# Hybrid decoder step: 128-column softmax rows, later constant loads, convolution taps ahead of the b unit

### What is the reference?

```python
def decoder_layer(x, p, ...):
    h = rmsnorm(x, g_mix_norm)
    q, k, v, b_gate, c_gate, hc = split(h @ w_in)         # D 1024; q 8x64, k and v 2x64, b c h 512 each
    q = rope(rmsnorm(q, g_q)); k = rope(rmsnorm(k, g_k))
    u = c_gate * hc
    # scores over the previous and the own block of 128 keys, window 128, one sink per head
    m = max(max(s), sink); e = exp(s - m)
    o_attn = (e / (sum(e) + exp(sink - m))) @ v
    o_conv = b_gate * (w0*u[t-2] + w1*u[t-1] + w2*u[t])
    x = x + concat(rmsnorm(o_attn), rmsnorm(o_conv)) @ w_o
    x = x + square(relu(rmsnorm(x) @ w_up)) @ w_down      # 4096 wide
    return x + sigmoid(rmsnorm(x) @ w_ple_gate) * (p @ w_ple)
```

### What was edited?

- Of the score columns, ScalarE copies the previous block's 128 out of PSUM (prev0 to prev3, new) and VectorE overwrites those with k <= q by the own block's (copy_predicated). Maximum, exponential and scaling then work on 128 columns a head instead of 256, and 8 transposes are made instead of 16. VectorE takes each transposed tile out of PSUM twice, times a 0/1 mask, into the two operands of the value matmul; before, ScalarE copied them.
- The constants are issued behind the fourth weight pair (pair 3 in the code, which counts the k and v weights as pair 0) instead of pair 1, the attention constants behind pair 4 instead of pair 2.
- VectorE computes the three convolution taps before it waits for the b unit; GpSimd multiplies them by the norm (conv_r), and VectorE multiplies b straight out of PSUM by that. Before, VectorE took b to SBUF and GpSimd made the product.
- Two activations on one column load ScalarE's tables for Exp and Sqrt ahead. The squares of the attention output are summed on GpSimd, and many steps stand at other units.

```diff
 SCORE_BANKS = (B6, B7, B4, B5)
 
 
-PE_AT = {"norm0": ("v", 0, 2), "sums_k": ("q", 1), "vt": ("q", 2), "sums_q": ("h", 0), "scores": ("c", 1),
-         "pt": ("b", 3), "pv": ("oc", 0), "norma": ("oc", 5), "normc": ("p", 7),
+PE_AT = {"norm0": ("v", 0, 2), "sums_k": ("q", 3), "vt": ("c", 0), "sums_q": ("h", 0), "scores": ("h", 1),
+         "pt": ("c", 3), "pv": ("b", 3), "normc": ("p", 7), "norma": ("oc", 2),
          "norm1": ("up", 2), "norm2": ("gt", 1, 0)}
 
-SIDE_AT = {"norm0": ("k", 0), "norm_k": ("q", 2), "vt": ("q", 3), "gain_q": ("c", 0), "rope_k": ("q", 3), "norm_q": ("b", 0),
-           "rope_q": ("h", 0), "mask_s": ("c", 3), "mask0": ("h", 1), "mask1": ("b", 1), "mask2": ("c", 2), "probs0": ("c", 2),
-           "mask3": ("h", 2), "probs1": ("h", 2), "probs2": ("b", 2), "probs3": ("h", 3), "probs_s": ("b", 3),
-           "pt": ("p", 4), "pv": ("oc", 1), "mix_a": ("oc", 3), "norma": ("oa", 0), "normc": ("oc", 0),
+SIDE_AT = {"norm0": ("k", 0), "norm_k": ("c", 0), "rope_k": ("c", 0), "gain_q": ("c", 0), "vt": ("h", 0), "norm_q": ("b", 0),
+           "rope_q": ("b", 0), "prev0": ("h", 1), "prev1": ("h", 1), "prev2": ("h", 1), "prev3": ("h", 1),
+           "mask0": ("b", 1), "mask1": ("b", 1), "mask2": ("c", 2), "mask3": ("h", 2), "probs0": ("h", 2), "probs1": ("h", 2),
+           "mask_s": ("b", 2), "probs2": ("b", 2), "probs3": ("b", 2), "roots": ("c", 3), "probs_s": ("c", 3),
+           "pt": ("h", 3), "pv": ("p", 4), "mix_a": ("oc", 0), "normc": ("oc", 0), "norma": ("oc", 3),
            "norm1": ("dn", 0), "norm2": ("gt", 0)}
 
 
...
-        s_m = place("s_m", [P, QT, 2, 2 * WIN])
+        s_m = place("s_m", [P, QT, 2, WIN])
...
+        def by_side(bank):
+
+            return banks[:, bank, :].rearrange("p (e s k) -> p e s k", e=2, s=2)
+
...
-            small = {1: [(const_in[:, :], "const", const_landed)],
-                     2: [(attn_in[:, :], "attn", attn_landed), (smp_in[:, :], "smp", attn_landed)],
+            small = {3: [(const_in[:, :], "const", const_landed)],
+                     4: [(attn_in[:, :], "attn", attn_landed), (smp_in[:, :], "smp", attn_landed)],
...
                 if name == "pt":
-                    pe.wait_ge(masked, QT)
+                    pe.wait_ge(merged, QT)
                     for j in range(QT):
                         pe.wait_ge(p_made, j + 1)
                         i, g = divmod(j, NKV)
-                        for s, b in enumerate(SCORE_BANKS[2 * g:2 * g + 2]):
-                            for e_ in range(2):
-                                m = 2 * i + e_
-                                e = pe.transpose(banks[:, b, m * P:(m + 1) * P], s_m[:, j, e_, s * WIN:(s + 1) * WIN], ident)
-                            if i:
-                                e.then_inc(p_t_full, 1)
+                        for e_ in range(2):
+                            m = 2 * i + e_
+                            e = pe.transpose(banks[:, SCORE_BANKS[2 + g], m * P:(m + 1) * P], s_m[:, j, e_, :], ident)
+                        if i:
+                            e.then_inc(p_t_full, 1)
...
                 if name == "pv":
-                    pe.wait_ge(p_t_made, QT)
-                    for s in range(2):
-                        for g in range(NKV):
+                    for g in range(NKV):
+                        pe.wait_ge(p_t_made, g + 1)
+                        for s in range(2):
...
                 if name == "norma":
-                    pe.wait_ge(o_summed, 1)
-                    pe.wait_ge(p_t_made, 3)
+                    pe.wait_ge(o_summed, 2)
+                    pe.wait_ge(p_t_made, 1)
                     pe.matmul(banks[:, B4, 0:NM], ones[:, :], o_sum[:, :], start=True, stop=True).then_inc(norma_full, 1)
                 if name == "normc":
                     pe.wait_ge(oc_summed, CT - 1)
-                    pe.wait_ge(p_t_made, 2)
...
+                    act.activation(root[:, 0:1], eps[:, 0:1], ACT.Exp)
...
+                if name in ("prev0", "prev1", "prev2", "prev3"):
+                    j = int(name[-1])
+                    act.wait_ge(score_full, j + 1)
+                    act.activation(s_m[:, j, :, :], by_side(SCORE_BANKS[j])[:, :, 0, :], ACT.Identity, bias=none_prev)\
+                        .then_inc(prev_made, 1)
...
-                if name == "pt":
-                    for i in range(QT):
-                        act.wait_ge(p_t_full, i + 1)
-                        act.activation(p_t[:, i // 2, i % 2, :], banks[:, SCORE_BANKS[i], :], ACT.Copy).then_inc(p_t_made, 1)
...
+                if name == "roots":
+                    act.activation(root[:, 0:1], eps[:, 0:1], ACT.Sqrt)
...
                 if kind == "b":
-                    act.wait_ge(oc_made, 2 * n + 2)
+                    wait_taken(act, "b", n)
...
+                if name == "mix_a":
+                    pool.wait_ge(o_squared, 1)
+                    pool.tensor_tensor(o_sq[:, 0:2, :], o_sq[:, 0:2, :], o_sq[:, 2:4, :], ALU.add).then_inc(o_summed, 1)
+                    pool.wait_ge(o_summed, 1)
+                    pool.tensor_tensor(o_sum[:, :], o_sq[:, 0, :], o_sq[:, 1, :], ALU.add).then_inc(o_summed, 1)
...
                 if kind == "b":
                     pool.wait_ge(conv_made, n + 1)
-                    wait_taken(pool, "b", n)
-                    pool.tensor_tensor(oc[:, n, 0:OWN], conv[:, 2, 0:OWN], b_z[:, n % 2, 0:OWN], ALU.mult).then_inc(oc_made, 1)
-                    pool.tensor_tensor(oc[:, n, OWN:NM], conv[:, 2, 2 + OWN:NC], b_z[:, n % 2, OWN:NM], ALU.mult)\
-                        .then_inc(oc_made, 1)
+                    if n == 0:
+                        pool.wait_ge(rstd0_made, 1)
+                    if n >= 2:
+                        wait_taken(pool, "b", n - 2)
+                    pool.tensor_tensor(conv_r[:, n % 2, 0:OWN], conv[:, 2, 0:OWN], rstd0[:, HALO:HALO + OWN], ALU.mult)\
+                        .then_inc(conv_scaled, 1)
+                    pool.tensor_tensor(conv_r[:, n % 2, OWN:NM], conv[:, 2, 2 + OWN:NC], rstd0[:, HALO + OWN:T], ALU.mult)\
+                        .then_inc(conv_scaled, 1)
...
                 if name in ("mask0", "mask1", "mask2", "mask3"):
                     j = int(name[-1])
                     pair = slice(2 * j, 2 * j + 2)
-                    dve.wait_ge(score_full, j + 1)
-                    dve.tensor_tensor(s_m[:, j, :, :], banks[:, SCORE_BANKS[j], :].rearrange("p (e k) -> p e k", e=2),
-                                      mask[:, None, :].broadcast_to([P, 2, 2 * WIN]), ALU.add).then_inc(masked, 1)
-                    dve.wait_ge(masked, j + 1)
+                    dve.wait_ge(prev_made, j + 1)
+                    dve.copy_predicated(s_m[:, j, :, :], is_own.bitcast(mybir.dt.int32)[:, None, :].broadcast_to([P, 2, WIN]),
+                                        by_side(SCORE_BANKS[j])[:, :, 1, :]).then_inc(merged, 1)
+                    dve.wait_ge(merged, j + 1)
                     dve.tensor_reduce(stat[:, mx, pair], s_m[:, j, :, :], AX, ALU.max).then_inc(max_step, 1)
...
                 if name == "pt":
+                    for g in range(NKV):
+                        dve.wait_ge(p_t_full, g + 1)
+                        for s, kept in enumerate((prev_t, own_t)):
+                            e = dve.tensor_tensor(by_tile(p_t[:, g, s, :], slice(0, QT * P)),
+                                                  by_tile(banks[:, SCORE_BANKS[2 + g], :], slice(0, QT * P)),
+                                                  kept[:, None, :].broadcast_to([P, QT, P]), ALU.mult)
+                        e.then_inc(p_t_made, 1)
...
+                if kind == "b":
+                    tap = [vec[:, V_CW + CT * i + n:V_CW + CT * i + n + 1] for i in range(3)]
+                    dve.wait_ge(u_made, 2 * n + 3)
+                    if n:
+                        dve.wait_ge(conv_scaled, 2 * n)
+                    dve.tensor_scalar(conv[:, 0, :], u[:, n, 0:NC], tap[0], None, ALU.mult).then_inc(tap_done, 1)
+                    dve.wait_ge(tap_done, 2 * n + 1)
+                    dve.scalar_tensor_tensor(conv[:, 1, :], u[:, n, 1:NC + 1], tap[1], conv[:, 0, :], ALU.mult, ALU.add)\
+                        .then_inc(tap_done, 1)
+                    dve.wait_ge(tap_done, 2 * n + 2)
+                    dve.scalar_tensor_tensor(conv[:, 2, :], u[:, n, 2:NC + 2], tap[2], conv[:, 1, :], ALU.mult, ALU.add)\
+                        .then_inc(conv_made, 1)
                 dve.wait_ge(seg_done, UNIT_DONE[kind, n])
...
                 if kind == "b":
-                    if n:
-                        dve.wait_ge(oc_made, 2 * n)
-                    dve.tensor_tensor(b_z[:, n % 2, :], out, rstd0[:, MAIN], ALU.mult).then_inc(free, 1)
-                    tap = [vec[:, V_CW + CT * i + n:V_CW + CT * i + n + 1] for i in range(3)]
-                    dve.wait_ge(u_made, 2 * n + 3)
-                    dve.tensor_scalar(conv[:, 0, :], u[:, n, 0:NC], tap[0], None, ALU.mult).then_inc(tap_done, 1)
```

(31 more changed lines are left out.)

### What did one profiled run look like?

How to read it: one execution, slowest core, us unless ns; L and a number is a source line. 1 busy time by engine, 2 the same in 40 slices (tenths; PEclk the granted TensorE clock), 3 DMA queues, 4 the chain that set the end, 5 groups by cost and what they waited for, 6 DMA issues and landing times.

```text
span 209.9 us, 4097 instructions; the slowest of 8 cores (208.3 to 209.9 us)
## 1 busy us (share of the span) xinstructions
PE 201.4 (96%) x1711; PEld 196.0 (93%) x1711; DVE 78.2 (37%) x248; ACT 36.5 (17%) x92; POOL 26.2 (12%) x68
## 2 busy tenths in 40 slices
PE   8789979999989999999999999999999999999993
PEld 8768969899959999999999999999999999999993
DVE  0365736698736762333333333401110111011553
ACT  2321010649581230000000000000000000000421
POOL 0000131122403571000000000000110110111000
PEclk9999999999999999999999999999999999999999
DMA  6799999999999999999999999999999950000011
GB/s 143 227 322 312 341 315 333 329 343 334 336 334 337 332 337 306 350 336 334 345 320 347 331 343 326 332 325 336 326 339 322 301 200 5 0 0 3 13 52 40
DMA packets 10626, 55.67 MB, mean 265 GB/s; under 512 B 1216, under 2 KB 2640, under 8 KB 4464
## 3 DMA queue, kind: packets, MB, share of 16 engines
q1 hardware_dynamic: 10464, 55.26, 80.2%
q10 hardware_dynamic: 144, 0.16, 0.2%
HBM read 54.46 MB, written 1.08 MB: 265 GB/s over the span
## 4 chain that ended last, share of the span: by engine, by line
PE 77%; DMA 9%; DVE 6%; SPq 4%; issue 2%; ACT 1%; POOL 1%; POOLq 0%
PE banks L498 73%; DMA weights<-in_w 9%; SPq L314 1%; DVE stat L768 1%; SPq L317 1%; PE banks L399 1%; PE banks L427 1%; SPq L336 1%; DVE s_m L765 1%; SPq L334 1%; ACT s_s L542 1%; ACT p_t L562 0%; PE banks L379 0%; DVE conv L855 0%; PE banks L358 0%
## 5 line engine op out<-in xcount | busy, mean ns | idle before, releaser
L498 PE MATMUL banks<-x1g,weights 128*128 128x132 f32 x512 | 57.9, 276 | 0.0
L498 PE MATMUL banks<-sq,weights 128*128 128x132 f32 x512 | 57.8, 276 | 0.0
L498 PEld LDWEIGHTS banks<-x1g,weights 128*128 128x128 f32 x512 | 57.8, 190 | 0.0
L498 PEld LDWEIGHTS banks<-sq,weights 128*128 128x128 f32 x512 | 57.7, 190 | 0.0
L498 PE MATMUL banks<-h,weights 128*128 128x134 f32 (+2 forms) x288 | 38.1, 291 | 3.4 <-DMA weights<-in_w_kv 1.9
L498 PEld LDWEIGHTS banks<-h,weights 128*128 128x128 f32 x288 | 35.3, 190 | 5.8 <-issue 3.7
L871 DVE TENSOR_SCALAR relu<-banks 128x132 f32<-128x132 f32 x32 | 9.4, 295 | 37.9 <-PE banks L498 37.9
L603 ACT ACTIVATE x2g<-x,vec_p 128x132 f32<-128x132 f32 x8 | 3.2, 405 | 112.2 <-DVE x L877 112.2
L875 DVE TENSOR_TENSOR t_scaled<-banks,rvar 128x132 f32<-128x132 f32 x8 | 2.4, 295 | 51.4 <-PE banks L498 51.4
L498 PE MATMUL banks<-x2g,weights 128*128 128x132 f32 x128 | 14.7, 276 | 0.0
L498 PEld LDWEIGHTS banks<-x2g,weights 128*128 128x128 f32 x128 | 14.6, 190 | 0.0
(11 more groups left out here) (154 smaller groups left out, 135.9 us busy)
## 6 DMA issues: line engine op xcount, KB each, us to landing
weights<-in_w SPq DMA_DIRECT2D x48, 1024.0 KB, 18.0
x<-in_x_t SPq DMA_DIRECT2D x4, 260.0 KB, 8.1
weights<-in_w_kv SPq DMA_DIRECT2D x4, 256.0 KB, 8.7
out_y_t<-x SPq DMA_DIRECT2D x8, 66.0 KB, 1.6
w_p<-in_w_p SPq DMA_DIRECT2D x2, 256.0 KB, 4.1
w_p<-in_w_p_rest SPq DMA_DIRECT2D x1, 512.0 KB, 27.4
const_in<-in_const SPq DMA_DIRECT2D x1, 388.0 KB, 12.3
out_u_t<-u SPq DMA_DIRECT2D x1, 272.0 KB, 6.8
```

The lines of the kernel that those rows point to most:

```text
L498: e = pe.matmul(bank, w[:, t * P:(t + 1) * P], operand(kind, k), start=(i == 0 and first), stop=(last and part is None))
```

### How fast was the old version?

| what | value |
|---|---|
| time, median of 3 runs | 211.85 us (211.67 to 212.98) |
| the profiled execution's own time, and its span on the slowest core | 212.01 us, 209.9 us |
| spans of the 8 cores | 208.3 to 209.9 us, granted clock 0.998 to 1.000 |
| PE busy | 201.4 us, 96% of the span |
| DVE, ACT, POOL busy | 78.2, 36.5, 26.2 us |
| DVE busy in 40 to 45, 45 to 50, 50 to 55 us | 3.54, 4.62, 3.80 us of 5 |
| DMA rate in 25 to 30 us | 326 GB/s |
| in_const, in_attn (as before) | 388 KB, 264 KB |
| the chain that ended last | PE 77%, DMA 9%, DVE 6% |

### Faster or slower?

The edit cost 0.98% of the run time.

| | before | after |
|---|---|---|
| time, median | 211.94 us (4 runs, 211.67 to 212.98) | 214.56 us (4 runs, 213.34 to 214.80) |
| ratio after to before | | 1.0098, 95% interval 1.0069 to 1.0128 |
| the profiled execution: time, span of the slowest core | 212.01, 209.9 us | 214.8, 213.0 us |
| spans of the 8 cores | 208.3 to 209.9 us | 209.4 to 213.0 us |
| PE, DVE, ACT, POOL busy (slowest core) | 201.4, 78.2, 36.5, 26.2 us | 203.7, 78.7, 34.7, 27.9 us |

The account below looks back on a forecast made before the run. TensorE was taken to bound the kernel nearly everywhere. 3.1 us removed, less 1.3 us paid again in front and 2.5 us waited at the transposes, gave a loss of 0.7 us: 212.5 us, range 209.8 to 214.6.

Parts of the forecast that it names:

- The waits at the transposes: TensorE reaches the transposes, now behind c3, at about 50.6 us and waits about 2.5 us for VectorE's softmax, until about 53.5 us.
- The part on ScalarE's exponentials delaying the last scalings: Before the transposes: 1.1 us of decode-row exponentials on ScalarE now stand in front of the last two scalings.
- The softmax step: VectorE's chain before the transposes: with half the maximum and the merge, each of four steps takes 1.3 us.
- The constants: At the start: k sums need constants, 1.2 us behind pair 3; about 1.3 of 1.5 us saved is paid again.
- The removed transposes and the wait ahead of the conv norm: On TensorE: half of 16 transposes go, about 0.9 us; the 0.7 us wait for copies of transposed probabilities goes.
- the faster way that the forecast named: VectorE's chain shorter than added up, TensorE's wait at the transposes under 1 us: 210.5 us.
- the forecast price of the slower side: Merges out of PSUM take 0.6 us each, waits for GpSimd's product add up: TensorE waits 4.5 us at transposes, 214.4 us.
- The sum of waits: Whole kernel: 3.1 us removed, less 1.3 us at the constants, less 2.5 us at the transposes: a loss of 0.7 us.

### Why was the prediction right in its waits and missed the clock?

The time came out at 214.56 us, 1.0% above the kernel before (211.94 us). The forecast was 212.5 us with a range up to 214.6 us, from a loss of 0.7 us in waits alone. The measured loss is 2.6 us. That it lies inside the range, by 0.04 us, is luck: the upper end stood for a much longer wait, not for a slower clock.

- **Main cause, not in the sum.** Of the 2.6 us some 2.0 us is a slower TensorE clock, and 0.6 us is what the waits cost beyond the gains. The change put TensorE's transposes of the probabilities behind the c3 unit, where the softmax isn't ready. TensorE waits there in pieces (1.20 and 0.35 us named in the trace, about 2.6 us in all), and behind them its granted clock falls on some cores from 2.4 to 1.2 GHz for a while. The units h3 and b3 then took 6.91 us on the slowest core instead of 3.90 us on one whose clock held. The same waits stood on all eight cores and the clock fell on four in the profiled execution; but the slowest of eight counts, and all four executions had such a core (mean clock 0.984 to 0.990). With TensorE multiplying ones during the same waits the clock of all eight cores held there in the profiled execution, and the kernel took 212.56 us, 2.0 us less and the same as the kernel before within the noise. The kernel before with only its transposes put behind c3 went from 211.94 to 219.85 us, with a lower clock on all eight cores: six fell behind the transposes, two behind a later pair of waits.
- **Waits and the clock.** The Trainium skill, page "TensorE: Matmul & The Clock Gate", section "HAM oscillation — how this bites in real kernels", tells of TensorE falling to half clock over waits between short stretches of work, so that the next stretch starts slowly; its waits are for DMA and about 3 to 5 us long. The traces here agree in kind, with shorter waits (1.20 us the longest piece) and for other engines: 32 records in 6.91 instead of 3.90 us.
- **The waits at the transposes.** Forecast: TensorE arrives at 50.6 us and waits 2.5 us in all, until VectorE has the decode probabilities at 53.5 us. Measured: it arrives at 48.5 to 49.2 us on seven cores and at 50.7 us on core 3, and starts the decode transposes 3.5 us later on each (52.0 to 52.75 us, 54.2 us on core 3), of which about 2.6 us is waiting. On the slowest core the two times were put 1.4 and 0.8 us too late, which for the most part cancels in the wait. (By the kernel before, which made its first transpose at 53.8 us on its slowest core, two units or 3.9 us earlier is 49.9 us and not 50.6.) Putting the transposes one unit later, which left about 0.9 us of the waits, gained 1.9 us over the kernel with the filled waits. The size was right, and so was the cause: with the decode rows' softmax put last on ScalarE and VectorE the transposes of the prompt rows were done about 1 us earlier, and the h3 unit behind them still started no earlier. The part on ScalarE's exponentials delaying the last scalings was true but didn't set the end.
- **The softmax step.** Estimated at 1.3 us instead of 1.8; measured 0.36 to 0.45 for the merge, 0.43 for the maximum and 0.5 for the small operations, 1.4 us.
- **The constants.** Forecast: of the wait for the first c unit's weights, 1.3 of 1.5 us is paid again in a wait for the constants. Right in kind: the waits for the streamed weights were 0.4 to 1.5 us on the eight cores before, and the waits for the constants 0.5 to 1.1 us after. The 1.5 us was the worst core's, though; on most cores there was less to win. The forecast doesn't agree with itself here: a c unit at 27.5 instead of 27.97 us is 0.5 us gained, and the sum books 0.2. It also took the attention constants at 264 KB, as before, where the changed kernel loads 328.5 KB.
- **The removed transposes and the wait ahead of the conv norm.** Forecast 0.9 and 0.7 us; the wait is gone from the trace. Neither was measured by itself. Together they fit the kernel with the transposes one unit later: 210.70 us, 0.6% faster than before, with about 0.9 us of waiting left. That is also the faster way that the forecast named, a wait under 1 us and 210.5 us.
- **What the forecast price of the slower side lacked.** It put 214.4 us down to 4.5 us of waiting. The time got there with about 2.6 us of waiting and a slower clock behind it.

The sum of waits is confirmed by the kernel with the filled waits, 212.56 us: a loss of 0.6 us at full clock where 0.7 us was forecast. Three of the four cores whose clock held agree (209.4, 209.7 and 209.8 us against a median of 208.9 us before); the fourth took 211.3 us, after a wait of 2.2 us for its first weights. The step that failed was to price a wait of TensorE by its length alone: the slower clock behind it was put at nothing, and cost 2.0 us.

### What carries over to other kernels?

Price a wait that a change puts into a busy TensorE twice: by its length, and by the clock behind it, which here cost up to 3.0 us behind about 2.6 us of waits. With several cores, count the worst core: a fall that hits half of them is paid in nearly every execution. A step hung onto TensorE's order belongs where its inputs are surely there; one unit later was worth 3.9 us here, and multiplications into a free bank during the wait 2.0 us.

### What was not expected of the hardware?

Waits in pieces, 1.20 us the longest and about 2.6 us in all within 3.5 us, sufficed for a fall to half clock, and with the same waits one core fell and another did not: h3 and b3 in 3.90 us on core 0 and 6.91 us on core 2, and the cores that fell changed from execution to execution. A single wait of 0.7 us in the kernel before and about 0.9 us in pieces with the transposes one unit later brought no fall on any core between 50 and 60 us in the profiled executions (in one later execution of the kernel before, of 213.55 us, one core had a mean clock of 0.992; where that fell is not known). With the transposes early in the kernel before, TensorE was idle for 2.4 to 3.0 us between 50 and 55 us on every core; six cores fell behind it, and two, with 2.8 and 2.9 us, went on at full clock until a later pair of waits. So the idle time alone doesn't decide it. What does was not tested and stays open.
